# Even layer: where the roots of the recurrence's head norm are taken, and the block order of the output projection

### What does this kernel compute?

```python
def rms_norm_2(x, w):
    xf = x.astype(jnp.float32)
    return xf * lax.rsqrt(jnp.mean(xf * xf, -1, keepdims=True) + RMS_EPS) * w.astype(jnp.float32)

def even_mixer(x, rel_bias, w_in, conv_w, a_log, dt_bias, norm_w, w_out):
    ...
    o_a = gated_delta_rule(q_a, k_a, v_a, g, beta)
    o_a = rms_norm_2(o_a, norm_w) * jax.nn.silu(z_a.astype(f32).reshape(bsz, seq, GDN_HEADS, GDN_DV))
    o_a = o_a.reshape(bsz, seq, GDN_V).astype(x.dtype)
    ...
    o_b = dilated_attention(q_b.reshape(shp), k_b.reshape(shp), v_b.reshape(shp), rel_bias).astype(x.dtype)
    return jnp.concatenate([o_a, o_b], axis=-1) @ w_out
```

### Which lines change?

The roots' Exp and the products with them leave the recurrence. The output projection of the even layer now gets the logarithms as `late`, takes the input blocks in the order 6, 7, 0, ..., 5, takes the roots of three heads at a time, and scales each head's block before the block is split. The conditions on `late` become conditions on the layer; the odd layer does what it did.

```diff
@@ recurrence_region, ScalarE
             for g in range(G):
                 act.wait_ge(R["head_sums"], at(n, g))
                 nc.scalar.activation(of(2, n, g), wide(6 + g), ACT.Ln, bias=C["rms_eps"][:, 0:1]).then_inc(R["log"], 1)
-            act.wait_ge(R["log"], 1)
-            nc.scalar.activation(sums[:, :, done], sums[:, :, done], ACT.Exp, scale=-0.5).then_inc(R["rstd"], 1)
             act.wait_ge(R["log"], 3)
-            nc.scalar.activation(sums[:, :, end], sums[:, :, end], ACT.Exp, scale=-0.5).then_inc(R["rstd"], 1)
@@ recurrence_region, VectorE
             for g in range(G):
-                gated(n, g)
-            rs = QKVZ[:, 2 * H:3 * H, :]
-            dve.wait_ge(R["rstd"], 1)
-            dve.wait_ge(R["og"], at(n, 1))
-            nc.vector.tensor_tensor(O[:, 0:H, done], O[:, 0:H, done], rs[:, :, done], ALU.mult).then_inc(R["final"], 1)
-            dve.wait_ge(R["rstd"], 2)
-            nc.vector.tensor_tensor(O[:, 0:H, end], O[:, 0:H, end], rs[:, :, end], ALU.mult).then_inc(R["final"], 1)
-            dve.wait_ge(R["final"], 2)
+                gated(NT - 1, g)
+            dve.wait_ge(R["og"], NT * G)
@@ layer_region
-    keys, order = None, [4, 5, 6, 7, 0, 1, 2, 3] if late else list(range(8))
+    keys, order = None, [4, 5, 6, 7, 0, 1, 2, 3] if layer else [6, 7, 0, 1, 2, 3, 4, 5]
@@ layer_region, ScalarE
             for i, k in enumerate(order):
-                if late and i == 2:
+                if not layer and i in (2, 3):
+                    roots = late[:, 3 * i - 6:3 * i - 3, :]
+                    nc.scalar.activation(roots, roots, ACT.Exp, scale=-0.5).then_inc(R["o_rstd"], 1)
+                if layer and i == 2:
                     nc.scalar.activation(late[:, 0:4, :], late[:, 0:4, :], ACT.Exp, scale=-0.5).then_inc(R["o_rstd"], 1)
-                if late and k < 4:
+                if k < (4 if layer else GDN_HEADS):
                     act.wait_ge(R["o_scaled"], k + 1)
                 split_high(nc, act, O, high_o, k, R["o_high"])
@@ layer_region, VectorE
+            def root_head(k):
+                dve.wait_ge(R["o_rstd"], k // 3 + 1)
+                nc.vector.tensor_tensor(O[:, k, :], O[:, k, :], late[:, k, :], ALU.mult).then_inc(R["o_scaled"], 1)
+
             for i, k in enumerate(order):
...
+                if not layer and i == 2:
+                    root_head(0)
+                if not layer and 2 <= i < 7:
+                    root_head(k + 1)
                 split_low(nc, dve, O, high_o, low_o, i, k, R["o_high"], R["o_low"])
@@ build
-        layer_region(nc, C, W, PS, E, x, OE, 0, odd={
+        layer_region(nc, C, W, PS, E, x, OE, 0, late=QKVZ[:, 2 * GDN_HEADS:3 * GDN_HEADS, :], odd={
```

More of the change, by code:

```diff
@@ L2231, in recurrence_region @@
                 "s1", "s2", "s3", "s4", "head_sums", "w_ready", "t0", "eg", "gl", "dec_exp", "tail_exp", "bb", "kr", "vr", "u", "o",
-                "o_sq", "sums_read", "log", "rstd", "col", "tail_sub", "dec_sub", "decm", "mt", "qk", "qe", "kb", "tt_mask", "tt0",
-                "t_ready", "tt_ready", "r", "st", "og", "final", "eb", "x", "masked", "cleared") as (block, R):
+                "o_sq", "sums_read", "log", "col", "tail_sub", "dec_sub", "decm", "mt", "qk", "qe", "kb", "tt_mask", "tt0",
+                "t_ready", "tt_ready", "r", "st", "og", "eb", "x", "masked", "cleared") as (block, R):
         @block.tensor
@@ L2544, in _ @@
                                 exponents(after, g)
-            n, done, end = NT - 1, slice(0, (NT - 1) * P), chunk(NT - 1)
+            n, done = NT - 1, slice(0, (NT - 1) * P)
             sums = QKVZ[:, 2 * H:3 * H, :]
@@ L3644, in _ @@
             for i, k in enumerate(order):
-                if late and i == 3:
+                if layer and i == 3:
                     scale_head(0)
-                if late and 4 <= i < 7:
+                if layer and 4 <= i < 7:
                     scale_head(k + 1)
+                if not layer and i == 2:
+                    root_head(0)
+                if not layer and 2 <= i < 7:
+                    root_head(k + 1)
                 split_low(nc, dve, O, high_o, low_o, i, k, R["o_high"], R["o_low"])
```

### Where does the old version spend its time?

How to read it: one execution, slowest core, us unless ns; L and a number is a source line. 1 busy time by engine, 2 the same in 40 slices (tenths; PEclk the granted TensorE clock), 3 DMA queues, 4 the chain that set the end, 5 groups by cost and what they waited for, 6 DMA issues and landing times. The chain is left out here.

```text
span 2916.0 us, 33247 instructions
## 1 busy us (share of the span) xinstructions
PE 2693.7 (92%) x13118; PEld 2163.4 (74%) x13118; DVE 1557.8 (53%) x2209; ACT 1045.6 (36%) x1584; POOL 449.5 (15%) x359
## 2 busy tenths in 40 slices
PE   6898999889899999978988998899998988899997
PEld 4677899667678888756777996687786765687776
DVE  3745665454546663265334664676734245567643
ACT  4653322533433322234423343422223346422222
POOL 4544434001010000000000442000021031300002
PEclk9999899889999999999998999999999999999999
DMA  4424000432123333222230001122233210222231
GB/s 141 151 83 148 2 1 1 148 97 97 53 65 101 101 93 93 90 68 64 82 107 6 1 2 51 58 91 90 86 110 98 93 58 9 66 93 90 91 105 61
DMA packets 82626, 222.09 MB, mean 76 GB/s; under 512 B 13293, under 2 KB 29950, under 8 KB 81284
## 3 DMA queue, kind: packets, MB, share of 16 engines
q1 hardware_dynamic: 78112, 205.49, 22.3%
q10 hardware_dynamic: 4360, 14.49, 1.4%
HBM read 213.60 MB, written 11.58 MB: 77 GB/s over the span
## 5 line engine op out<-in xcount | busy, mean ns | idle before, releaser
L230 DVE TENSOR_TENSOR w_low<-w_raw,w_high 128x1024 fp32r<-128x1024 f32 (+2 forms) x338 | 407.2, 1206 | 878.2 <-ACT w_high L220 878.1
L292 PE MATMUL bank<-x_high,w_high 128*128 128x512 f32 x1840 | 743.2, 404 | 46.5 <-DVE x_low L486 20.4
L293 PE MATMUL bank<-x_low,w_high 128*128 128x512 f32 x1840 | 734.3, 399 | 0.0
L294 PE MATMUL bank<-x_high,w_low 128*128 128x512 f32 x1840 | 732.4, 398 | 0.0
L220 ACT ACTIVATE w_high<-w_raw 128x1024 fp32r<-128x1024 f32 (+2 forms) x380 | 386.2, 1019 | 624.0 <-PE bank L294 501.2
L292 PEld LDWEIGHTS bank<-x_high,w_high 128*128 128x128 f32 x1840 | 349.0, 190 | 157.2 <-issue 60.5
L293 PEld LDWEIGHTS bank<-x_low,w_high 128*128 128x128 f32 x1840 | 349.3, 190 | 88.3 <-issue 5.5
L294 PEld LDWEIGHTS bank<-x_high,w_low 128*128 128x128 f32 x1840 | 349.1, 190 | 83.2
L292 PE MATMUL bank<-f_high,w_high 128*128 128x512 f32 x528 | 208.7, 395 | 0.9 <-DVE w_low L230 0.9
L294 PE MATMUL bank<-f_high,w_low 128*128 128x512 f32 x528 | 209.2, 396 | 0.0
L293 PE MATMUL bank<-f_low,w_high 128*128 128x512 f32 x528 | 209.1, 396 | 0.0
(11 more groups left out here) (607 smaller groups left out, 4236.5 us busy)
## 6 DMA issues: line engine op xcount, KB each, us to landing
w_raw<-in_ffn_in_dram SPq DMA_DIRECT2D x132, 512.0 KB, 3.4
w_raw<-in_ffn_out_dram SPq DMA_DIRECT2D x48, 512.0 KB, 3.5
w_raw<-in_gdn_in_dram SPq DMA_DIRECT2D x24, 512.0 KB, 3.4
w_raw<-in_mix_in_dram SPq DMA_DIRECT2D x22, 512.0 KB, 3.5
w_raw<-in_ffn_out_dram SPq DMA_DIRECT2D x24, 384.0 KB, 3.1
w_raw<-in_swa_qk_dram SPq DMA_DIRECT2D x12, 512.0 KB, 3.5
bias_rows<-bias_row ACTq DMA_DIRECT2D x4, 1280.0 KB, 14.7
w_raw<-in_mix_gate_a_dram SPq DMA_DIRECT2D x8, 512.0 KB, 3.5
```

The costliest lines, as they stand in the source:

```text
L230: (on or self.nc.vector).tensor_tensor(self.low[c % SPLIT][:, 0:w], self.raw[c % RAW][:, 0:w], self.high[c % SPLIT][:, 0:w].bitcast(F32), ...
L292: nc.tensor.matmul(out, wh, high[:, k, :], start=first + at == 0, stop=False)
L293: nc.tensor.matmul(out, wh, low[:, k, :], start=False, stop=False)
L294: last = nc.tensor.matmul(out, wl, high[:, k, :], start=False, stop=first + at == depth - 1)
```

### How long did it take before?

| What | Before |
| --- | --- |
| Median of three runs | 2922.65 us (2920.97 to 2925.04) |
| The profiled execution's own time | 2918.25 us |
| Span of the profile | 2916.0 us |
| TensorE matmul (PE) busy | 2693.7 us, 92% |
| VectorE (DVE) busy | 1557.8 us, 53% |
| ScalarE (ACT) busy | 1045.6 us, 36% |
| GpSimd (POOL) busy | 449.5 us, 15% |
| Mean granted TensorE clock | 0.962 |

### What was expected?

TensorE was taken to bound the kernel as a whole but to wait at the change. An output projection starting 7.1 us earlier plus 0.4 us of clock gave 2922.65 - 7.5 = 2915.2 us, range 2911.5 to 2919.0.

### Faster or slower?

The edit hardly moved the run time (-0.36%).

| What | Before | After |
| --- | --- | --- |
| First measurement, median of five runs | 2922.65 us (2920.97 to 2925.04) | 2910.45 us (2908.23 to 2918.37) |
| Its ratio, 95% interval | | 0.9964 (0.9949 to 0.9979) |
| Second measurement, another session: 33 and 11 runs | 2922.38 us (2914.51 to 2929.02) | 2917.69 us (2907.79 to 2921.88) |
| Its ratio, 95% interval | | 0.9991 (0.9978 to 1.0004) |
| Profiled execution's own time | 2918.25 us | 2910.45 us |

The first measurement is the result of the change: faster by 0.36%. Its five runs of before are the three known ahead and two more. The second measurement alone does not exclude no change; with all runs of the two kernels from both sessions, 16 of the change average 2915.4 us and 49 of before 2921.6 us, 6.1 us less, give or take 2.7. So the sign is safe and the size is not, to a few microseconds; the experiments say why.

A forecast was written before the change was run, and what follows sets the result against it.

The forecast's parts named there:

- The start of the first product: Even layer's output projection: first product near 1765.97 us instead of 1773.06, 7.1 us earlier, modelled on the odd layer's start.
- The feed: Output projection's input: block three, the first needing a root, ready near 1770.8 us, while TensorE still has 18 products.
- The feared break-up of the first group: Output projection: late roots keep the lower clock through 62 further products, 0.2 us extra each, 2928 us; slower had chance 0.05.
- The clock at the gap: Before the output projection: full clock may survive the new gap of about 3.3 us, up to 2 us more, 0.4 counted.
- beyond 0.2% faster: Whole kernel's time: faster by over 0.2%, chance 0.68, against 0.27 for within 0.2% and 0.05 for slower.

### Why was the prediction right in its mechanism and short of the first measurement?

**The main cause.** The change takes 7.0 us out of TensorE's wait between the even layer's recurrence and its output projection: from the last logarithm's end to the first product it took 9.7 us in all three profiles with the roots still in the recurrence, and 2.7 us in all three of the changed kernel. All of it reaches the end. From the logarithm to the program's end the kernel takes 1152.7 us with the old gap and 1145.7 and 1145.8 us in two of three profiles of the change; the third has 1143.2. Over all runs of both sessions the change is 6.1 us faster, give or take 2.7.

**The start of the first product.** The forecast took the odd layer's restart as its model: 1.04 us for the change of region and 1.61 more for two splits, so 2.65 us behind the logarithm and 7.1 us earlier. Measured were 2.75 and 7.0.

**The feed.** The forecast had the first rooted block ready 7.5 us behind the logarithm, before TensorE is through the 18 products of the two blocks that need no root. It was ready after 7.2 us and taken up after 8.6. With the exponentials and scalings left out, the first output block came 22.3 us behind the logarithm, as with them. The forecast had taken all 18 products at half clock; eight ran at half, 0.43 us apart, and the others 0.23 us apart. The slack of 1.4 us hangs on those eight: by an estimate from these rows, 18 products at 0.23 us from 2.75 us on would be through after 7.0 us, and TensorE would have waited some 0.2 us. The feared break-up of the first group, with TensorE held at half clock for 62 products more, did not happen: its products ran on without a gap, and the clock rose again after 3.4 us. The Trainium skill, in "ScalarE: Activation LUTs", section "What ACT_TABLE_LOAD costs", states 1.28 us for a table load and some 1.4 us of draining on top. The load of 1.28 us is what this trace has; no draining is seen, as the copies end at 1767.34 and the exponential starts at 1768.65, and here the measurement decides.

**The order.** Both parts are needed. The new order with the roots left in the recurrence had the gap of before (9.7 us) and its time (ratio 1.0006). The moved roots with the old order had a gap of 6.3 us and reached the end 2.9 us sooner; the timed runs, 2921.85 against 2922.38 us, could not tell that from nothing; at equal granted clock they put it at 1.9 us (within 1.1).

**The clock at the gap: 0.4 us counted, about 0.2 found.** The forecast asked whether the full clock would survive a gap of 3.3 us, and counted 0.4 of at most 2 us. It survived the gap and fell all the same, 1.2 us into the products in the first profile of the change and 0.6 us in the two others. From the first product to the first output block's use the kernel before took 19.7 us, the changed one 19.5.

**Where it missed.** The sum was 7.5 us; the first measurement gave 12.2 us by medians, or 0.36% (10.5 us) by the ratio. The median of 2910.45 us lies 1 us below the stated range, 2911.5 to 2919.0; by the ratio the time is 2912.1 us, just inside it. The step that failed is that the clock was weighed at the gap alone, at 0.4 us, and put at nothing everywhere else. The range of 3.8 us to either side is about the 4 us by which the three runs known then differed, while 33 later ones spread over 14.5. Two things stand in its place:

- In the layer norm behind the projection the clock fell differently in one of three profiles of the same code: 0.90 granted over 35 us instead of 0.80. There the norm's pair of products on the squares took 1.10 us instead of 2.05, and that profile reached the end 2.6 us sooner than the other two.
- Ahead of the change, in code that it does not touch, the last logarithm ended anywhere from 1760.9 to 1773.0 us in eight profiles. In 44 runs of the kernel before the time goes with the granted clock of the run: eight runs at 0.962 took 2916.6 us on average, seven at 0.956 took 2928.2, so 1.9 us for each 0.001. The five runs of the change that were measured first had a mean of 0.962 and 2912.2 us, eleven later ones 0.9595 and 2916.9 us: the 4.7 us between two measurements of one kernel are what that slope gives (2.5 x 1.9 = 4.8).

Taken at equal clock, by one slope fitted through all runs, the change is 4.1 us faster in the first set and 4.2 in the second (each within 1.6). That is less than 7.0, since the shorter gap also raises the run's mean clock: about 6.9 us less at half clock, 3.45 us of 2,910 or 0.0012, is worth 2.3 us on that slope. The sum, 6.5, is near the 7.0 of the traces. What the 12.2 us held beyond this would then be the clock of those runs; that is reckoned from the slope and not shown, as the runs of before in the first measurement have no clock on record. So it was in part luck that the first measurement came out beyond 0.2% faster, the outcome that the forecast held likeliest: the second gave 0.09%. What decides between the two courses of the clock in unchanged code stayed open, and no run tried it.

### What carries over to other kernels?

A normalization whose factor multiplies whole blocks of a projection's input can give its root and scaling to the consumer, and gains the whole of it only if the consumer has other input to begin with: here the move alone cut 3.5 us of the gap and the independent blocks first another 3.5. Before counting on it, check that the first dependent block is ready before the independent ones are used up; here it was, with 1.4 us to spare, but by the estimate above only because eight of the products ahead of it ran at half clock. And compare traces from a common event next to the change rather than by their ends: 7 us showed to a tenth there, while whole executions of unchanged code spread over 14.5 us.

### What did the runs show of the hardware?

The granted clock can fall after TensorE has resumed. After an idle time of 3.4 us the first five products ran at full clock in one profile of the change (the first two in the two others), and only then came 3.4 us at 0.51. The Trainium skill, in "TensorE: Matmul & The Clock Gate", section "What's actually happening", warns that the number of slow products differs from run to run of the same kernel. In these three profiles the number was the same, eight; what differed was where they began: the fall came 4.0 us behind the logarithm in one and 3.3 us in the two others. In the kernel before it came 3.3 us behind the logarithm too, with TensorE idle throughout.

The same code gave 2914.5 to 2929.0 us over 33 executions. In three profiles with the old gap (two of the kernel before, one with only the block order changed) the spans differ by 11 us, wholly in the part ahead of the last logarithm; what follows it repeated within 0.1 us.
